# Wide up products split half a unit ahead, the second layer's embedding product in pieces elsewhere, and that layer's gates begun on half of x

## The chip, the cores and the metric

The kernel runs on one core of a Trainium2 chip. Five engines have instruction queues of their own: PE (matrix products; PEld is its loading of weights), DVE (vector), ACT (activation), POOL, and SP, which here only issues transfers. The metric is the time of one execution on the device in microseconds; three executions of the kernel before gave 1404.95 (median), 1403.29 and 1405.65.

## The reference, cut to what matters

256 tokens of width 1024 pass through two layers and then a second block (convolution, sparse attention, pooling, a mixture of 32 experts). The change lies in the second half of each of the two layers, the same for both but for its weights:

```
h = rms_norm(x) * mlp_norm                  # 256 x 1024
x = x + relu(h @ w_up)**2 @ w_down          # w_up 1024 x 4096, w_down 4096 x 1024
e = rms_norm(p[l] @ ple_proj) * ple_norm    # p[l] 256 x 256, ple_proj 256 x 1024
x = x + e * sigmoid(x @ ple_gate)           # ple_gate 1024 x 1024
```

All inputs are float32.

## The kernel before, in words

A float32 product is made of three passes in a shorter format. Each operand is split into a high part and a low part (the rest), and high x high, high x low and low x high are summed in PSUM; low x low is left out. Weights arrive in 2 MB units through a ring of three slots (`ring`), issued by SP in the order of `weight_units`, each when the unit three places before it has been read. ACT copies half a unit to its high part (`split_high`, line 2455, into one of four buffers), and DVE subtracts it from the unit to get the low part (`split_low`, line 1753, in place in the ring). PE waits for the low part.

`feed_forward(l)` exists once per engine and is called for layers 0 and 1.

- **up** (`split_features`): w_up comes in 8 units `("up", l, c)` of 512 columns, each in two halves of 256. For each 128 columns and each of 8 slices of the inner dimension PE makes three products of 256 tokens (line 938), so 48 to a half. Two column blocks fill one PSUM bank of 512. ACT takes a bank with Relu (2438), and DVE squares it (2094), casts it to its high part (2095) and subtracts for the low part (2096). The first unit (`split_first`) is interleaved with the turning of x into h.
- **down** (`split_down`): 8 units, 48 products of 512 columns each; four units make the left half of the output columns (n = 0) and four the right half.
- **gate**: x is turned again by 16 transposes in 4 banks (`("x_gate", l)`), p is turned (`pT`), then come the embedding product (16 products at line 920), its normalisation, and the gate products (96 at line 938) in two units.

What an engine does is in program order on each queue, with semaphores between queues. ACT and DVE interleave the splits for later weights with the taking of results, so where a split stands in their program matters. In the up loop both engines split unit c + 1 whole, then deal with the two banks of unit c.

Of the kernel before, what the change touches and what calls it, by code (L numbers as in the profile page):

```python
# [186 lines left out]
def weight_units(a):  # L187
# [23 lines left out]
    def mlp(l):  # L211
# [6 lines left out]
        units.append((("ple", l), [(grid(0, 2, D), kcn(a["ple_proj"][l]))]))  # L218
# [24 lines left out]
def build(nc, a, out):  # L243
    ctx = ExitStack()
    with ctx:
# [140 lines left out]
        p_tok, pT = blocks(half(40), NT), blocks(half(41), 2)  # L386
        ple_raw, gate_s, ple_squares = (blocks(page(i, 2), NT) for i in (0, 2, 4))
# [125 lines left out]
        turned_high, turned_low = as_parts("turned_high", xn_at, KC * S), as_parts("turned_low", hT_at, KC * S)  # L513
# [358 lines left out]
        def _(pe):  # L872
# [67 lines left out]

            def split_features(name, tag, after=(None, None), first=False, turned_as=None):
# [28 lines left out]
            def split_first(name, tag, turned_as, between):  # L970

                pair = [banks.take(pe, *tag, s) for s in range(2)]

                def column(s, i, ks):
                    high, low_ = half_ready(name, s)
                    m = slice(i * P, (i + 1) * P)
                    for k in ks:
                        a = slice(k * S, (k + 1) * S)
                        if i == 0 and s == 0 and k % 2 == 0:
                            banks.wait_read(pe, *turned_as, k // 2)  # L980
                        last = three_passes(pair[s].ap[:, i * S:(i + 1) * S], high[:, k, m], low_[:, k, m],
                                            turned_high[:, a], turned_low[:, a], True, k == 0, k == KC - 1)
                    return last
# [6 lines left out]
                for s in range(2):  # L990
                    column(s, 1, range(KC)).then_inc(pair[s].full, 1)
                    half_read[(name, s)] = (pair[s].full, pair[s].use + 1)
                read_by(pair[1], *name)

            def split_tokens(name, tag, after=(None, None), turned_as=None):

                pair = [banks.take(pe, *tag, t) for t in range(NT)]
                for s in range(2):
                    high, low_ = half_ready(name, s)
                    for t in range(NT):  # L1000
# [6 lines left out]
                        if s == 1:  # L1007
                            last.then_inc(pair[t].full, 1)
                    if s == 0:
# [376 lines left out]

            def feed_forward(l):
# [20 lines left out]
                for t in range(NT):  # L1408
                    banks.wait_read(pe, "down", l, 0, t)
                turn_some(("x_gate", l), (0, 1))  # L1410
                pe.wait_ge(sem("p_landed"), 16 * (l + 1))
                bank = banks.take(pe, "pT", l)
                transposes([(bank.ap[:, k * S + t * P:k * S + (t + 1) * P], p_tok[:, t, k * P:(k + 1) * P])
                            for k in range(2) for t in range(NT)], bank)
                for t in range(NT):
                    banks.wait_read(pe, "down", l, 1, t)
                turn_some(("x_gate", l), (2, 3))
                if l == 0:

# [8 lines left out]
                banks.wait_read(pe, "pT", l)  # L1428
                w = blocks(weights(pe, "ple", l)[:, 0:2 * D], 2)
                for n in range(2):  # L1430
                    bank = to_tokens(("ple", l, n), w[:, :, n * 512:(n + 1) * 512], pT, 2, 512)
                read_by(bank, "ple", l)
# [4 lines left out]
                split_tokens(("gate", l, 0), ("gate", l, 0), turned_as=("x_gate", l))  # L1437
# [39 lines left out]
            def turn_late():  # L1477
                pe.wait_ge(sem("ple_added"), 2 * NT)
                turn_some(("h_att",), (2, 3))

# [15 lines left out]
            turn_heads("kT", k_tok)  # L1496
            for tag in ("qT", "kT"):
                for c in range(4):
                    banks.wait_read(pe, tag, c)
            attend("att", lambda h: qT[:, h, :], lambda h: kT[:, h, :],  # L1500
                   lambda h, k: v_att[:, k, h * P:(h + 1) * P], "att_prob", prob, probT)
            for c in range(4):
# [206 lines left out]
        def _(dve):  # L1709
# [370 lines left out]
            def feed_forward(l):  # L2080
                for c in range(8):
                    if c < 7:
                        split_low("up", l, c + 1)
                    else:
                        split_low("down", l, 0, 0)
                    if c == 0:
                        scales(2 if l == 0 else 4)
                        step(v.tensor_tensor(rstd2, rstd, rstd, ALU.mult))
                    for i in range(2):
                        banks.wait_read(dve, "up", l, c, i)  # L2090
                        buf = relu[:, (2 * c + i) % 4, :]
                        chunk = 4 * c + 2 * i
                        cols = slice(chunk * S, (chunk + 2) * S)
                        step(v.tensor_tensor(buf, buf, buf, ALU.mult))
                        step(v.tensor_copy(actT_high[:, cols], buf))
                        v.tensor_tensor(act_low(chunk * S, 2 * S), buf, actT_high[:, cols].bitcast(F32), ALU.subtract)\
                            .then_inc(sem("act_ready"), 1)
# [937 lines left out]
```

## Time and profile before

| | before |
|---|---|
| median of three executions | 1404.95 us |
| profiled execution, time | 1403.15 us |
| profiled execution, span | 1401.2 us |
| PE busy | 1190.8 us (85%) |
| DVE busy | 601.7 us (43%) |
| ACT busy | 427.4 us (31%) |
| chain that ended last: PE, DMA, DVE, ACT | 61%, 22%, 5%, 2% |

The chain that ended last goes back from the last instruction, at each step to what released it; a share in it is time that the program's end waited on. The share of busy time is a mean over stages with different limits, so each stage is read for itself. All times below are from the start of the span of the profiled execution.

### The profile page before, as it was taken

The page shows a single profiled execution, that of the slowest core. Times are in us where ns is not written, and L with a number is a line of the kernel's source. Part 1 is how long each engine was busy: PE and PEld are TensorE (multiplying, and loading weights), DVE is VectorE, ACT ScalarE, POOL GpSimd, SP SyncE. Part 2 cuts the span into 40 slices and gives each one's busy share as a digit, 9 for nine tenths or more (in the row PEclk, how much of TensorE's full clock was granted, in tenths as well). Part 3 has the DMA queues.
Part 4 walks back from the last instruction along what each step waited for, and adds up shares of the span by engine and source line. Part 5 has one row for each costly group of instructions (what it writes and reads, how often), then busy time and mean ns, then how long its engine had stood idle before and what let it go on. Part 6 is the DMA issues. An engine that isn't in the chain of part 4 may idle for free.

```text
span 1401.2 us, 19213 instructions
## 1 busy us (share of the span) xinstructions
PE 1190.8 (85%) x8218; PEld 870.0 (62%) x8218; DVE 601.7 (43%) x991; ACT 427.4 (31%) x667; POOL 23.1 (2%) x46
## 2 busy tenths in 40 slices
PE   6999989999999999999999999898763756647566
PEld 6998766699887787599988777654330312213131
DVE  5678634576643666366644548833100101101011
ACT  4653210444433585354432431643010000000001
POOL 4000000000000000000000000000000000000000
PEclk9999999999999999999999999999887867878799
DMA  8353669355554555144554724778999999999996
GB/s 272 133 190 111 209 231 354 130 185 184 199 208 156 203 180 180 61 178 182 182 180 153 243 71 152 270 301 312 427 427 429 427 427 428 429 428 427 429 421 260
DMA packets 103131, 363.30 MB, mean 259 GB/s; under 512 B 7860, under 2 KB 13312, under 8 KB 92176
## 3 DMA queue, kind: packets, MB, share of 16 engines
q1 hardware_dynamic: 100736, 357.64, 66.1%
q0 software_dynamic: 2176, 4.50, 1.1%
q8 instruction: 59, 0.97, 0.3%
q14 instruction: 16, 0.13, 0.0%
q10 hardware_dynamic: 144, 0.07, 0.0%
HBM read 361.13 MB, written 1.05 MB: 258 GB/s over the span
## 4 chain that ended last, share of the span: by engine, by line
PE 61%; DMA 22%; DVE 5%; ACT 2%; issue 1%; SPq 1%; DVEq 0%; ACTq 0%
PE bank L938 33%; DMA arena<-in_exp_w 21%; PE bank L640 7%; PE bank L1052 3%; PE bank L910 3%; PE bank L1245 2%; PE bank L920 2%; PE bank L877 1%; PE bank L1602 1%; DMA ring<-in_exp_w 1%; SPq L2857 1%; PE bank L1274 1%; PE bank L1290 1%; PE bank L1302 1%; DVE low_w L1753 1%
## 5 line engine op out<-in xcount | busy, mean ns | idle before, releaser
L640 PE MATMUL bank<-arena 128*32 128x512 f32 x880 | 186.7, 689 | 73.3 <-DMA arena<-in_exp_w 73.3
L1753 DVE TENSOR_TENSOR low_w<-ring,split_high 128x2048 fp32r<-128x2048 f32 x84 | 189.6, 2288 | 103.9 <-ACT split_high L2455 103.9
L938 PE MATMUL bank<-turned_high,low_w 128*128 128x256 f32 x720 | 204.6, 284 | 0.0
L2455 ACT ACTIVATE split_high<-ring 128x2048 fp32r<-128x2048 f32 x84 | 157.7, 1916 | 136.6 <-DMA ring<-in_w_down 66.9
L640 PE MATMUL bank<-ring,arena 128*32 128x512 f32 x528 | 94.2, 696 | 76.8 <-DMA arena<-in_exp_w 75.7
L938 PE MATMUL bank<-turned_high,split_high 128*128 128x256 f32 x512 | 145.8, 285 | 3.0 <-DVE turned_low L1768 3.0
L938 PE MATMUL bank<-turned_low,split_high 128*128 128x256 f32 x512 | 144.9, 283 | 0.0
L938 PEld LDWEIGHTS bank<-turned_high,low_w 128*128 128x128 f32 x720 | 139.1, 193 | 0.0
L640 PEld LDWEIGHTS bank<-arena 128*32 128x32 f32 x880 | 48.2, 125 | 135.0 <-issue 134.8
L792 DVE TENSOR_TENSOR arena<-arena,bank 128x512 f32<-128x512 f32 x8 | 5.5, 688 | 269.2 <-PE bank L640 241.9
L640 PEld LDWEIGHTS bank<-ring,arena 128*32 128x32 f32 x528 | 26.5, 126 | 140.3 <-issue 139.1
L938 PEld LDWEIGHTS bank<-turned_high,split_high 128*128 128x128 f32 x512 | 98.2, 192 | 3.9 <-issue 3.9
L2438 ACT ACTIVATE arena<-bank 128x512 f32<-128x512 f32 (+1 forms) x85 | 49.3, 593 | 165.7 <-PE bank L938 136.2
L938 PE MATMUL bank<-split_high,actT_high 128*128 128x512 f32 x256 | 99.6, 389 | 0.0
L938 PE MATMUL bank<-low_w,actT_high 128*128 128x512 f32 x256 | 99.6, 389 | 0.0
L938 PEld LDWEIGHTS bank<-turned_low,split_high 128*128 128x128 f32 x512 | 98.3, 192 | 0.5 <-issue 0.5
L841 ACT ACTIVATE arena<-bank 128x512 f32<-128x512 f32 x8 | 4.8, 597 | 237.0 <-PE bank L640 237.0
L938 PE MATMUL bank<-split_high,actT_low 128*128 128x512 f32 x192 | 74.7, 389 | 0.0
L938 PE MATMUL bank<-low_w,turned_high 128*128 128x512 f32 x176 | 68.6, 390 | 0.0
L938 PE MATMUL bank<-split_high,turned_high 128*128 128x512 f32 x160 | 63.4, 396 | 1.5 <-DVE turned_low L1768 1.5
L938 PE MATMUL bank<-turned_high,split_high_in 128*128 128x256 f32 x208 | 60.9, 293 | 3.4 <-DVE small L1805 3.4
L938 PE MATMUL bank<-split_high,turned_low 128*128 128x512 f32 x160 | 62.3, 389 | 0.0
(472 smaller groups left out, 1930.4 us busy)
## 6 DMA issues: line engine op xcount, KB each, us to landing
arena<-in_exp_w SPq DMA_DIRECT2D x51, 2048.0 KB, 23.2
ring<-in_exp_w SPq DMA_DIRECT2D x33, 2048.0 KB, 19.5
ring<-in_w_up SPq DMA_DIRECT2D x16, 2048.0 KB, 9.0
ring<-in_w_down SPq DMA_DIRECT2D x16, 2048.0 KB, 7.8
ring<-in_mod_w SPq DMA_DIRECT2D x12, 2048.0 KB, 8.7
arena<-in_exp_w SPq DMA_DIRECT2D x33, 512.0 KB, 14.2
ring<-in_w_in_ar SPq DMA_DIRECT2D x6, 2048.0 KB, 8.5
ring<-in_w_qkv SPq DMA_DIRECT2D x6, 2048.0 KB, 8.1
```

Of the source, the lines that this page charges most:

```text
L640: last = nc.tensor.matmul(mb[bank][strip(e), :], act[:, k, strip(e)], w[e][:, k, cols], start=(k == 0), stop=(k == n_k - 1), skip_group_ch ...
L877: last = nc.tensor.transpose(dst, src, ident[0:src.shape[0], 0:src.shape[0]])
L910: last = mm(bank.ap[:, i * S:(i + 1) * S], w[:, k, m:m + P], act[:, k, :], start=(k == 0), stop=(k == kcs - 1))
L920: last = mm(bank.ap[:, 0:n], act[:, k, t * P:(t + 1) * P], w[:, k, 0:n], start=(k == 0), stop=(k == kcs - 1))
L938: last = mm(dst, *pair, start=(start and i == 0), stop=(stop and i == 2))
L1052: last = mm(bank.ap[:, :], hT3[:, k, t * P:(t + 1) * P], w[:, k, :], start=(k == 0), stop=(k == KC - 1), skip_group_check=True)
L1245: last = mm(mod_bank.ap[strip, :], cond3[:, k, at:at + STRIP], w[:, k, :], start=(c == 0 and k < 4), stop=(c == MOD_UNITS - 1 and k >= 4), ...
L1274: last = mm(bank.ap[b, at], ab[b, 4 * g + i, 0, b], near_inv[b, 4 * g + i, :], start=True, stop=True)
L1290: last = mm(bank.ap[b, at], near_invT[b, 4 * g + i, :], a_inv[b, 4 * g + i, :], start=True, stop=True)
L1753: v.tensor_tensor(low_of(name, s), half_of(slot(name), name, s), high_of(name, s).bitcast(F32), ALU.subtract).then_inc(sem("split_low"), 1)
L2438: s.activation(dst, src, func, scale=scale).then_inc(bank.freed, 1)
L2455: nc.scalar.activation(high_of(name, s), half_of(slot(name), name, s), ACT.Copy)\
```

## The change

**Up products.** The low and the high part of h now lie behind each other in one tile (`turned_parts`), so one product with the high weights takes both as 512 columns, and a second one with the low weights takes the high part as 256 columns. They go to one bank each 128 columns wide: its left half holds high weights x low h, its right half the other two passes. A bank thus holds one column block, and the two halves of it have to be added: ACT copies the left half to SBUF, DVE adds the right half, does relu and square in one instruction, ACT makes the high part, and DVE subtracts for the low part. The splits in the up loop are made by half units, three halves ahead.

```
+            def both_parts(bank, w_high, w_low, k):
+                low_and_high = blocks(turned_parts, 2)[:, :, k * S:(k + 1) * S]
+                high = turned_high[:, k * S:(k + 1) * S]
+                def by_high():
+                    return mm(blocks(bank.ap, 2), w_high, low_and_high, start=(k == 0), stop=(k == KC - 1),
+                              skip_group_check=True)
+                def by_low():
+                    return mm(bank.ap[:, S:2 * S], w_low, high, start=False, stop=False, skip_group_check=True)
...
 # PE, feed_forward
-                split_first(("up", l, 0), ("up", l, 0), ("h_mlp", l), turn_late)
+                split_first(("up", l, 0), ("h_mlp", l), turn_late)
                 for c in range(1, 8):
-                    split_features(("up", l, c), ("up", l, c))
+                    split_up(("up", l, c))
...
 # DVE, feed_forward
+                def hidden_low(n):
+                    dve.wait_ge(sem("act_high"), 16 * l + n + 1)
+                    v.tensor_tensor(act_low(2 * n * S, 2 * S), relu[:, n % 4, :], actT_high[:, cols].bitcast(F32),
+                                    ALU.subtract).then_inc(sem("act_ready"), 1)
...
+                half_ahead(split_low, 2)
+                for n in range(16):
+                    half_ahead(split_low, n + 3)
...
+                        hidden_low(n - 1)
+                    for m in (2 * i, 2 * i + 1):
+                        bank = banks.read(dve, "up", l, c, m)
+                        dve.wait_ge(sem("up_taken"), 32 * l + 4 * c + m + 1)
+                        v.tensor_tensor(part, part, bank.ap[:, S:2 * S], ALU.add).then_inc(bank.freed, 1)
+                        banks.wait_read(dve, "up", l, c, m)
+                    v.scalar_tensor_tensor(buf, buf, 0.0, buf, ALU.max, ALU.mult).then_inc(sem("act_squared"), 1)
+                    dve.wait_ge(sem("act_squared"), 16 * l + n + 1)
...
 # ACT, feed_forward
+                half_ahead(split_high, 2)
+                for n in range(16):
+                    half_ahead(split_high, n + 3)
+                    if n >= 4 or l:
+                        act.wait_ge(sem("act_ready"), 16 * l + n - 3)
+                    for m in (2 * i, 2 * i + 1):
+                        bank = banks.read(act, "up", l, c, m)
+                        s.activation(relu[:, n % 4, (m % 2) * S:(m % 2 + 1) * S], bank.ap[:, 0:S], ACT.Copy)\
+                            .then_inc(sem("up_taken"), 1)
+                    act.wait_ge(sem("act_squared"), 16 * l + n + 1)
+                    s.activation(actT_high[:, 2 * n * S:2 * (n + 1) * S], relu[:, n % 4, :], ACT.Copy)\
+                        .then_inc(sem("act_high"), 1)
```

On ACT the loop over the halves of layer 0 begins like this before the change (57, 58, 55, 56 are the four buffers of high weights; `arena` is the relu buffer):

```order
L2455 ACTIVATE split_high_57<-ring 128x2048 [waits bank_full7,slot_landed0]
L2455 ACTIVATE split_high_58<-ring 128x2048 [waits bank_full2]
L2438 ACTIVATE arena<-bank 128x512 [waits bank_full1]
L2438 ACTIVATE arena<-bank 128x512 [waits bank_full2]
L2455 ACTIVATE split_high_55<-ring 128x2048 [waits bank_full1,slot_landed1]
L2455 ACTIVATE split_high_56<-ring 128x2048 [waits bank_full2]
L2438 ACTIVATE arena<-bank 128x512 [waits bank_full5]
```

and like this after it, at the same place:

```order
L2537 ACTIVATE split_high_57<-ring 128x2048 [waits bank_full7,slot_landed0]
L2537 ACTIVATE split_high_58<-ring 128x2048 [waits bank_full2]
L2711 ACTIVATE arena<-bank 128x256 [waits bank_full1]
L2711 ACTIVATE arena<-bank 128x256 [waits bank_full5]
L2714 ACTIVATE actT_high<-arena 128x512 [waits act_squared]
L2537 ACTIVATE split_high_55<-ring 128x2048 [waits bank_full5,slot_landed1]
L2711 ACTIVATE arena<-bank 128x256 [waits bank_full2]
L2711 ACTIVATE arena<-bank 128x256 [waits bank_full6]
L2714 ACTIVATE actT_high<-arena 128x512 [waits act_squared]
```

Between two splits of ACT there now stands an instruction that waits for DVE's square of the same half (`act_squared`); before, none of ACT's instructions there waited for that. On DVE the same stretch is, before (low_w is the weights' low part):

```order
L1753 TENSOR_TENSOR low_w_50<-ring,split_high_55 128x8x256 [waits split_high]
L1753 TENSOR_TENSOR low_w_50<-ring,split_high_56 128x8x256 [waits split_high]
L2094 TENSOR_TENSOR arena<-arena 128x512 [waits bank_freed5]
L2095 CAST actT_high<-arena 128x512 [waits dve_step]
L2096 TENSOR_TENSOR actT_low<-arena,actT_high 128x512 [waits dve_step]
L2094 TENSOR_TENSOR arena<-arena 128x512 [waits bank_freed6]
```

and after:

```order
L2172 SCALAR_TENSOR_TENSOR arena<-arena 128x512 [waits bank_freed5]
L1817 TENSOR_TENSOR low_w_50<-ring,split_high_55 128x8x256 [waits split_high,act_squared]
L2148 TENSOR_TENSOR actT_low<-arena,actT_high 128x512 [waits act_high]
L2169 TENSOR_TENSOR arena<-arena,bank 128x256 [waits up_taken,bank_full2]
L2169 TENSOR_TENSOR arena<-arena,bank 128x256 [waits up_taken,bank_full6,bank_freed2]
L2172 SCALAR_TENSOR_TENSOR arena<-arena 128x512 [waits bank_freed6]
L1817 TENSOR_TENSOR low_w_50<-ring,split_high_56 128x8x256 [waits split_high,act_squared]
```

The split of one half (1817) now stands between the square of one half (2172) and the low part, the sums and the square of the next.

**Embedding product of layer 1.** Its weights leave the ring: POOL loads them into `spare` early in layer 0. p is turned in layer 0's gate stage, and four pieces of two products each (`late_ple`) stand after the last turning for the attention's projections, after the turning of its keys, after the attention, and after the turning of h in layer 1. ACT takes each to SBUF.

```
+            def late_ple(n, t):
+                bank = banks.take(pe, "ple", 1, n, t)
+                for k in range(2):
+                    last = mm(bank.ap[:, :], pT[1][:, k, t * P:(t + 1) * P], late_ple_w[:, k, n * 512:(n + 1) * 512],
+                              start=(k == 0), stop=(k == 1))
+                last.then_inc(bank.full, 1)
...
+            pool.dma_start(late_ple_w, kcn(a["ple_proj"][1])).then_inc(sem("p_landed"), 16)
...
+            sp.wait_ge(sem("ple_added"), 4 * NT)
             load_early((1, 1), (1, 2), (1, 3), (2, 0))
```

**Gates of layer 1.** The left half of x is turned after the second of the right half's four down units. The gate products of the first 128 tokens begin on it, and the right half is turned behind them (`middle`).

```
                         split_down(l, n, kb, pair)
+                        if l and n == 1 and kb == 1:
+                            turn_gate_half(0)
...
+                split_tokens(("gate", l, 0), ("gate", l, 0), turned_as=("x_gate", l),
+                             middle=(lambda: turn_gate_half(1)) if l else None)
```

On PE this is, before, the way from the last product of down to the first of the gate (const,x: x turned; const,arena: p turned; ring,arena: embedding product):

```order
L938 MATMUL bank<-low_w_51,actT_high 128x512
L877 MATMUL bank<-const,x 128x128 [waits bank_freed5,bank_freed2,bank_freed1]
...
L877 MATMUL bank<-const,arena 128x128 [waits bank_freed7,p_landed]
L877 MATMUL bank<-const,arena 128x128 x3
L877 MATMUL bank<-const,x 128x128 [waits bank_freed0,bank_freed4,bank_freed3]
...
L920 MATMUL bank<-ring,arena 128x512 [waits bank_freed2,slot_landed0,bank_freed7]
...
L938 MATMUL bank<-split_high_55,turned_high 128x512 [waits split_low,bank_freed5,bank_freed7,bank_freed6]
```

and after, from the last product of down to the second turning:

```order
L944 MATMUL bank<-low_w_51,actT_high 128x512
L944 MATMUL bank<-split_high_55,turned_parts 128x512 [waits split_low,bank_freed2,bank_freed5,bank_freed4]
...
L944 MATMUL bank<-low_w_49,turned_parts 128x512
L883 MATMUL bank<-const,x 128x128 [waits bank_freed6,bank_freed1,bank_freed0]
L883 MATMUL bank<-const,x 128x128 x3
L883 MATMUL bank<-const,x 128x128 [waits bank_freed7]
L883 MATMUL bank<-const,x 128x128 x3
```

The gate products now follow the down products at once, and nothing of the embedding stands between.

## Rows read from the trace of the kernel before

**Rows 1.** The page, part 4: the chain that ended last, by line.

```profile
PE bank L938 33%; DMA arena<-in_exp_w 21%; PE bank L640 7%; PE bank L1052 3%; PE bank L910 3%; PE bank L1245 2%; PE bank L920 2%; PE bank L877 1%; PE bank L1602 1%; DMA ring<-in_exp_w 1%; SPq L2857 1%; PE bank L1274 1%; PE bank L1290 1%; PE bank L1302 1%; DVE low_w L1753 1%
```

**Rows 2.** Chain in order of time: start, us, what; both layers.

```profile
269.96 176.58 PE bank L938 x1128
...
603.16 165.71 PE bank L938 x1080
768.88 7.99 DMA ring<-in_ple_gate
...
782.12 7.13 PE bank L920 x16
789.26 21.81 PE bank L938 x96
```

**Rows 3.** Timeline of PE: start, us, line, out<-in, shapes; up and down.

```profile
299.79 0.28 PE L938 MATMUL bank<-turned_high,low_w 128*128 128x256 f32 x1
...
301.23 0.28 PE L938 MATMUL bank<-turned_high,low_w 128*128 128x256 f32 x1
```

**Rows 4.** The same view: down of layer 1 and the stretch behind it.

```profile
751.69 0.39 PE L938 MATMUL bank<-split_high,actT_high 128*128 128x512 f32 x1
...
752.37 0.39 PE L938 MATMUL bank<-split_high,actT_high 128*128 128x512 f32 x1
...
779.58 1.03 PE L877 MATMUL bank<-const,x 128*128 128x128 f32 x8
780.45 0.60 PE L877 MATMUL bank<-const,arena 128*128 128x128 f32 x4
```

**Rows 5.** Timeline of DVE, first up units of both layers.

```profile
278.81 0.69 DVE L2094 TENSOR_TENSOR arena<-arena 128x512 f32<-128x512 f32 x1
279.54 0.43 DVE L2095 CAST actT_high<-arena 128x512 fp32r<-128x512 f32 x1
280.00 0.69 DVE L2096 TENSOR_TENSOR actT_low<-arena,actT_high 128x512 fp32r<-128x512 f32 x1
280.61 0.68 DVE L2094 TENSOR_TENSOR arena<-arena 128x512 f32<-128x512 f32 x1
...
282.40 4.49 DVE L1753 TENSOR_TENSOR low_w<-ring,split_high 128x2048 fp32r<-128x2048 f32 x2
286.80 0.68 DVE L2094 TENSOR_TENSOR arena<-arena 128x512 f32<-128x512 f32 x1
...
613.30 0.69 DVE L2094 TENSOR_TENSOR arena<-arena 128x512 f32<-128x512 f32 x1
```

**Rows 6.** Timeline of ACT, layer 0's first up units.

```profile
275.99 0.60 ACT L2438 ACTIVATE arena<-bank 128x512 f32<-128x512 f32 x1 [0.20 <-PE bank L938]
278.87 0.60 ACT L2438 ACTIVATE arena<-bank 128x512 f32<-128x512 f32 x1 [2.28 <-PE bank L938]
279.36 3.71 ACT L2455 ACTIVATE split_high<-ring 128x2048 fp32r<-128x2048 f32 x2
```

**Rows 7.** Groups by line and shape: busy us, mean ns | idle before.

```profile
L2455 ACT ACTIVATE split_high<-ring 128x2048 fp32r<-128x2048 f32 x84 | 157.7, 1916 | 136.6 <-DMA ring<-in_w_down 66.9 <-DMA ring<-in_ple_gate 34.4 <-PE bank L1052 21.1
L2798 ACT ACTIVATE xn<-x 128x512 f32<-128x512 f32 x4 | 2.5, 628 | 10.7 <-DVE x L2345 10.7
L1974 DVE TENSOR_TENSOR arena<-bank,const 128x256 f32<-128x256 f32 x8 | 3.3, 416 | 2.7 <-PE bank L1209 2.7
L797 DVE SCALAR_TENSOR_TENSOR arena<-bank,small,arena 128x512 f32<-128x512 f32 x16 | 12.0, 751 | 64.3 <-PE bank L640 50.3 <-PE bank L678 14.0
```

**Rows 8.** Timeline of PE: two places where it stood idle.

```profile
179.40 2.10 PE L1274 MATMUL bank<-arena 64*64 64x64 f32 x38 [2.87 <-issue]
...
603.16 0.36 PE L938 MATMUL bank<-turned_high,split_high 128*128 128x256 f32 x1 [1.49 <-DVE turned_low L1768]
```

**Rows 9.** Windows of 4 us: busy by engine (instructions), granted PE clock, DMA share, GB/s.

```profile
180.00:184.00 4.00, 4.00 (x45) 1.82 (x41) 0.00 (x0) 0.97 (x3) 0.00 (x0) 0.62 0.02 7
...
552.00:556.00 4.00, 3.37 (x20) 2.51 (x19) 3.40 (x20) 3.63 (x13) 0.00 (x0) 1.00 0.97 370
```

More of the change, by code:

```diff
@@ L939, in three_passes, with split_up @@
                 return last
+            def both_parts(bank, w_high, w_low, k):
[6 more added lines that the diff above has]
+                    return mm(bank.ap[:, S:2 * S], w_low, high, start=False, stop=False, skip_group_check=True)
+                if k == 0:
+                    by_high()
+                    return by_low()
+                by_low()
+                return by_high()
+            def split_up(name):
+                for s in range(2):
+                    high, low_ = half_ready(name, s)
+                    for i in range(2):
+                        m = slice(i * P, (i + 1) * P)
+                        bank = banks.take(pe, *name, 2 * s + i)
+                        for k in range(KC):
+                            last = both_parts(bank, high[:, k, m], low_[:, k, m], k)
+                        last.then_inc(bank.full, 1)
+                    half_read[(name, s)] = (bank.full, bank.use + 1)
+                read_by(bank, *name)
             def split_features(name, tag, after=(None, None), first=False, turned_as=None):
@@ L968, in split_features, with split_first @@
                         after[s]()
-            def split_first(name, tag, turned_as, between):
-                pair = [banks.take(pe, *tag, s) for s in range(2)]
+            def split_first(name, turned_as, between):
+                opened = {}
                 def column(s, i, ks):
@@ L990, in split_first, with split_tokens @@
                 for s in range(2):
[L991 to L995, printed above, removed]
+                    column(s, 1, range(KC))
+                    half_read[(name, s)] = (opened[(s, 1)].full, opened[(s, 1)].use + 1)
+                read_by(opened[(1, 1)], *name)
+            def split_tokens(name, tag, after=(None, None), turned_as=None, middle=None):
                 pair = [banks.take(pe, *tag, t) for t in range(NT)]
@@ L1008, in split_tokens @@
                             last.then_inc(pair[t].full, 1)
+                        if middle and s == 0 and t == 0:
+                            middle()
                     if s == 0:
@@ L1385, in _, with turn_p @@
                 out_piece("w_out", n, t, range(4, KC))
+            def turn_p(l):
+                pe.wait_ge(sem("p_landed"), 32 * (l + 1) - 16 * l)
+                bank = banks.take(pe, "pT", l)
+                transposes([(bank.ap[:, k * S + t * P:k * S + (t + 1) * P], p_tok[:, t, k * P:(k + 1) * P])
+                            for k in range(2) for t in range(NT)], bank)
+            def late_ple(n, t):
[3 more added lines that the diff above has]
+                              start=(k == 0), stop=(k == 1))
+                last.then_inc(bank.full, 1)
             def feed_forward(l):
@@ L1407, in feed_forward @@
                         split_down(l, n, kb, pair)
[L1408 to L1417, printed above, removed]
+                        if l and n == 1 and kb == 1:
+                            turn_gate_half(0)
                 if l == 0:
+                    turn_gate_half(0)
+                    turn_p(l)
+                    turn_gate_half(1)
                     banks.wait_read(pe, "mod")
@@ L1426, in feed_forward @@
                     last.then_inc(bank.full, 1)
[L1428 to L1432, printed above, removed]
+                    banks.wait_read(pe, "pT", l)
+                    w = blocks(weights(pe, "ple", l)[:, 0:2 * D], 2)
+                    for n in range(2):
+                        bank = to_tokens(("ple", l, n), w[:, :, n * 512:(n + 1) * 512], pT[0], 2, 512)
+                    read_by(bank, "ple", l)
                 def turn_early():
@@ L2656, in feed_forward @@
                     take_highs(("h_att",), (0, 1), norm_weight)
+                    evacuate(pT[1], ACT.Copy, "pT", 1)
                 take_gate(1)
```

133 lines of the change are left out of this document (79 added, 54 removed).

## Prediction

> **What bounds the kernel now.** I read the page's chain of waits first, by line [rows 1]: the three-pass products at line 938 are 33% of the path that sets the end; expert weights follow with 21%, and the next PE line has 7%. Then the chain in order of time [rows 2]. The reader is to see two long unbroken pieces of PE, 176.58 us in layer 0 and 165.71 us in layer 1, and after the second one three steps one behind the other: 7.99 us of waiting for gate weights, 7.13 us of the embedding product, 21.81 us of gate products. The timeline of PE gives the size of one product: in up, twelve of 256 columns in 1.44 us, 0.120 us each [rows 3]; in down, three of 512 columns in 0.68 us, 0.2267 us each [rows 4]. 744 x 0.120 + 384 x 0.2267 = 176.3 us, which is the first piece: up and down run on PE without a gap. So a saving on PE there counts in full, as long as what feeds PE keeps its pace. ACT's and DVE's timelines [rows 5, 6, 7] show that feeding; on them the change decides.
>
> Before the change PE's half unit of up (48 products) takes 48 x 0.120 = 5.76 us. DVE's work for it is 2.20 (a split, half of 286.80 - 282.40) + 0.73 + 0.46 + 0.61 (start to start, 278.81 to 280.61) = 4.00 us [rows 5], ACT's is 1.92 + 0.63 = 2.5 us [rows 6, 7]. Neither waits for a result of the other in the middle of a half, so both keep up.
>
> **Up, on PE.** Three products of 0.120 = 0.360 us become one of 512 columns and one of 256: 0.2267 + 0.120 = 0.3467 us. 13.3 ns saved x 512 pairs in two layers = 6.8 us. A half unit then takes 16 x 0.3467 = 5.55 us. That the wide product takes its 512 columns in two stretches has no row; if it cost as much as two narrow ones, the half would take 5.76 us as before.
>
> The trace has 0.120 and 0.2267 us, which is 13.3 ns above the columns divided by 2.4 per ns in both sizes [rows 3, 4]. The Trainium skill (TensorE: Matmul & The Clock Gate, section Back-to-back issue gap) puts that excess at about 2.5 ns; by it a dropped product would be worth 2.5 x 512 = 1.3 us and not 6.8. The row decides, and the sum keeps 6.8 us.
>
> **Up, between ACT and DVE.** This is the step on which the forecast rests. The order rows of the change show that ACT's high copy of half n waits for DVE's square of half n, and that ACT's next split (half n + 4) stands behind that copy. On DVE the low part of those weights stands ahead of the low part of h, the sums and the square of half n + 1. Both queues run in order, so one square leads to the next by a closed chain of steps, none beside another: hand-over 0.04 (278.81 + 0.69 to 279.54) [rows 5]; high copy 0.52 (the nearest row is 0.63 for SBUF to SBUF at 512 columns [rows 7], less 0.11 by which ACT's next instruction starts before the end of the one ahead, 278.87 + 0.60 to 279.36 [rows 6]); split on ACT 1.92 [rows 7]; hand-over 0.04; split on DVE 2.20; low part of h 0.61 (280.00 to 280.61) [rows 5]; two sums of 0.46 (0.416 for one of 256 columns with a bank [rows 7], and a hand-over); square 0.75 (the nearest scalar_tensor_tensor of 512 columns [rows 7]). Sum 7.00 us for each half, against PE's 5.55. The loop and not PE then sets the pace. Bounds: 6.65 us with every hand-over at nothing and the sums at 0.36; 7.4 us with 0.1 us more at each of four hand-overs.
>
> What it costs. In layer 0 DVE is free for the first results at 278.81 [rows 5], so the first square ends at 278.81 + 0.92 + 0.75 = 280.48, and the fifteenth 14 loops later, 378.48. The last half needs no split any more: high copy, low part, sums, square and three hand-overs, 2.99 us, 381.47. Behind its high copy (0.56) come ACT's split of the first half of the second down unit (1.92), a hand-over, and DVE's (2.29): 386.28. Before, PE began that unit at 269.96 + 744 x 0.120 + 10.88 = 370.12 (48 x 0.2267 = 10.88 a unit) [rows 2, 4]. So down is 16.2 us late in layer 0. Seen from PE: it has about 4 us in hand at half 4, loses 1.45 a half, waits from half 7 on, and waits once more, 4.6 us, ahead of the second down unit. In layer 1 DVE begins at 613.30 [rows 5], 0.50 later by a piece of the embedding that ACT now takes there: first square 615.47, same steps, 721.27 against 603.16 + 89.28 + 10.88 = 703.32, 17.95 us late. Together **+34.1 us**, the 6.8 us of PE swallowed in it. One tenth of a us in the loop is 28 x 0.1 = 2.8 us; with the bounds +24 to +45. From there down takes as long as before: splits alone cost DVE 2 x 2.20 of 10.88 us a unit.
>
> **Embedding product of layer 1.** In the chain of before 7.13 us go with it (counted below). What is added: the turning of p in layer 0's gate stage, 4 transposes, 0.44 us (half of the 0.87 between the first and the second row of the stretch behind down [rows 4]); four pieces of 2 products, 2 x 0.4456 = 0.89 us each (7.13 / 16 [rows 2]); and a copy of 0.5 us on ACT for each. Two pieces lie where PE waits (for one, 1.49 us at 603.16 [rows 8]). I count the turning and two short waits around the attention for +1.8; the bounds are 0, all covered, and 4 x 0.89 + 0.44 + 0.6 = 4.6, none covered. POOL's load is early in layer 0, long ahead, and the ring loses one unit, which moves the gate weights forward.
>
> SP's early loads of the experts now also wait for the end of layer 1's gate. They stand behind the last ring loads on that queue, which wait for about the same moment, so I price this at 0.
>
> **Gate of layer 1.** From the end of down to the end of the gate products now: 779.58 to 789.26 + 21.81 = 811.07, 31.49 us [rows 2, 4]. After: one turning of x moved into down, 0.87, the other among the gate products, 0.87, and 21.81: 23.55. **-7.9 us**. What would be late next is the gate's first unit; with the embedding unit gone it takes the slot released one unit (10.88 us) sooner, and the wait of 7.99 ends at 776.87 [rows 2], so it lands near 766, ahead of need. DVE's low part of x for the left half is made within down, where it has slack.
>
> **Clock.** Before, the clock stood at 0.62 over the 4 us behind one pause of 2.87 us of PE, while a window of 4 us with PE busy for 3.37 was granted 1.00 [rows 8, 9]. The pause of 4.6 us ahead of the second down unit is longer than the first, in each layer: (1 - 0.62) x 4 = 1.5 us each, **+3** (0 to 6). The pauses of 1.45 us in 7.00 leave PE busy 79%, near the 84% of the second row; I count nothing for them.
>
> **Sum.** 34.1 + 1.8 - 7.9 + 3.0 = +31.0 on the profiled execution's 1403.15: 1434.2. That execution is 1.8 us below the median of the runs, so I say **1435**. Everything behind layer 1 is released by the events ahead of it, so the shift passes to the end. Adding the bounds, not all at once on one side, the forecast alone reaches 1421 to 1450.
>
> DVE's hand-overs carry a part of that. With a wait between two of DVE's instructions the rows show 0.73 from start to start, without one 0.61, same shape [rows 5]. The Trainium skill (VectorE: DVE Perf Modes, section The DRAIN you can't avoid) says that a semaphore between DVE operations costs nothing beyond the drain that is there anyway; with three of them at 0.12 less the loop would be 6.64 us and the time about 1425. The rows speak against it, and I keep 7.00.
>
> **Rivals.** (A) The loop does not set the pace, PE stays the bound: -6.8 - 7.9 + 1.8 = -12.9, 1392 by the median. For it: by plain sums DVE has 2.20 + 0.61 + 0.92 + 0.75 = 4.48 us a half and ACT 1.92 + 0.52 and two copies from a bank, each under the 0.60 of a bank twice as wide [rows 6], at most 3.6; both are below 5.55. Against it: the order rows. It decides from a loop of about 5.6 us down: in layer 0, 14 loops must give back the 16.2 us and the 3.4 us saved on PE, 1.4 each. No row makes the loop that short. 7%. (B) The clock falls in the pauses of up as well: a half then costs PE 16 x 0.667 = 10.7 us, more than the loop, and each such half adds 3.7. If every second of the 20 stalled halves is hit, +37, about 1472. For it: PE pauses in every half, 0.62 after one pause [rows 9]. Against: the window with 3.37 of 4 at full clock. 7%. (C) The gate's part is not saved, because x's left half or the gate weights are late in their turn: +7.9, 1443. For it: DVE is late there when it comes out of up; against: that half of x is summed two down units (21.8 us) ahead of its turning. 5%. (D) The change of up is too small to see: PE waits only ahead of down, once in each layer, and the gate's -7.9 cancels it, 1404; this takes a loop of about 6.0 us (34.1 - 28 x 1.0 = 6.1, + 1.8 - 7.9 = 0). 2%.
>
> **How the numbers follow.** Forecast 79%, 1421 to 1450 for itself; C lies within that. With A, D and B left out mostly, 1420 to 1450 holds some 8 in 10. A measurement of this kernel tells about 0.2% from no change, 2.8 us. Faster is A, with a share for unknowns of the same sign: 0.08; within 0.2% is D: 0.03; slower is the rest: 0.89.
>
> **What the profile after would show.** Right: between 290 and 380 us DVE's squares 7.0 us apart; PE waiting about 1.45 us a half on DVE's low part of the weights, from the seventh or eighth half on, and 4 to 5 us ahead of the second down unit; ACT's high copy waiting on DVE's square and the split right behind it; products of up 0.227 and 0.120 us. In layer 1 the gate products directly behind down, no wait for gate weights in the chain, about 23.5 us to the last of them. Wrong: squares 5.5 us apart and PE without gaps in up (A); a clock near 0.6 within up (B); a pause between down and gate (C). The forecast as a whole would be wrong if ACT's copy did not wait for DVE for as long as the order says, or if a step of the loop is much shorter than its nearest row.

## The result, and the profile after

| | before | after |
|---|---|---|
| median | 1404.96 us | 1437.18 us (1432.17 to 1439.9, four executions) |
| ratio | | 1.0227, 95% interval 1.0195 to 1.0259 |
| profiled execution: time, span | 1403.15, 1401.2 us | 1439.03, 1436.8 us |

The forecast was 1435, 1420 to 1450. The after page, part 4, by line, has the three-pass products (now line 944) at 19% of the path, where line 938 had 33% [rows 1]. ACT's splits (2537) and DVE's sums and squares of up (2169, 2172) have come into the path. The products of up are now at lines 953 (512 columns, high weights) and 957 (256 columns, low weights), and neither line is among those shown:

```profile
PE 48%; DMA 21%; DVE 10%; ACT 7%; issue 6%; SPq 1%; DVEq 0%; ACTq 0%
DMA arena<-in_exp_w 20%; PE bank L944 19%; PE bank L646 7%; ACT split_high L2537 4%; PE bank L1092 3%; PE bank L916 3%; PE bank L1285 2%; PE bank L883 2%; DVE arena L2169 2%; DVE low_w L1817 2%; DVE arena L2172 2%; PE bank L1666 1%; PE bank L926 1%; DVE actT_low L2148 1%; ACT arena L2711 1%
```

Timeline of DVE in up of layer 0 (start, us, line, operation; in brackets the idle time ahead and what ended it):

```profile
294.20 0.69 DVE L2172 SCALAR_TENSOR_TENSOR arena<-arena 128x512 f32<-128x512 f32 x1
297.47 2.29 DVE L1817 TENSOR_TENSOR low_w<-ring,split_high 128x2048 fp32r<-128x2048 f32 x1 [2.57 <-ACT split_high L2537]
299.68 0.68 DVE L2148 TENSOR_TENSOR actT_low<-arena,actT_high 128x512 fp32r<-128x512 f32 x1
300.28 0.87 DVE L2169 TENSOR_TENSOR arena<-arena,bank 128x256 f32<-128x256 f32 x2
301.18 0.69 DVE L2172 SCALAR_TENSOR_TENSOR arena<-arena 128x512 f32<-128x512 f32 x1
```

and of ACT over the same loop:

```profile
294.93 0.63 ACT L2714 ACTIVATE actT_high<-arena 128x512 fp32r<-128x512 f32 x1 [4.00 <-DVE arena L2172]
295.46 1.90 ACT L2537 ACTIVATE split_high<-ring 128x2048 fp32r<-128x2048 f32 x1
```

The two are to be read as one ring: square at 294.20, copy at 294.93, ACT's split at 295.46, DVE's split at 297.47, low part at 299.68, sums at 300.28, next square at 301.18. From square to square 6.98 us; of the 28 rounds of the two layers 27 took 6.97 or 6.98 us, and one took 7.34. In a round DVE stands idle for 2.57 us and ACT for 4.00, each waiting for the other; neither is short of time. What PE waits for, over both layers up to the attention block behind them (line, what for: us in total, times, longest):

```profile
PE bank L953 <- DVE low_w L1817: 14.7, 14, 1.1
PE bank L944 <- DVE low_w L1817: 13.2, 6, 4.2
PE bank L953 <- DVE arena L2169: 4.0, 1, 4.0
```

Fourteen waits of about 1.1 us in up, two of 1.2 in each layer in the first down unit, and one of 4.2 in each layer ahead of the second. The forecast was 1.45 and 4.6; the profile counts a product of 512 columns as busy for 0.40 us though the next follows after some 0.23, and that hides part of each wait. Before, PE had none of these: its products ran on in one piece [rows 2]. The chain in order of time, long pieces of layers 0 and 1:

```profile
386.90 77.85 PE bank L944 x336
...
742.13 57.60 PE bank L944 x240
800.60 24.50 PE bank L944 x108
825.97 19.07 PE bank L944 x84
```

The last three pieces are down and gate of layer 1 with only the two turnings between them: the 7.99 us of waiting for gate weights and the 7.13 of the embedding product [rows 2] are gone from the chain. The two do not add up to a saving. In the 7.99 us, up to 776.87, it was ACT's split that waited; PE still worked on the last down unit, up to the first turning at 779.58 [rows 4]. What PE is spared is the embedding product, the turning of p and 0.2 us of waiting. This saving is swallowed by the two late starts, 386.90 and 742.13. Before, the second down unit began at 370.21 and 703.41 (the prediction's sums have 370.12 and 703.32):

```profile
370.21 0.39 PE L938 MATMUL bank<-split_high,actT_high 128*128 128x512 f32 x1
...
703.41 0.39 PE L938 MATMUL bank<-split_high,actT_high 128*128 128x512 f32 x1
```

### The profile page after: what moved, and what is told of

The parts are those of the page before. It is cut to its first block, busy times and chain, and to the rows that moved or that the text cites. A ratio compares the mean times of both kernels' runs of the same rounds, so it can differ in the third digit from the quotient of the medians.

```text
span 1436.8 us, 18383 instructions
## 1 busy us (share of the span) xinstructions
PE 1199.5 (83%) x7706; PEld 845.2 (59%) x7706; DVE 613.2 (43%) x1023; ACT 445.3 (31%) x731; POOL 23.9 (2%) x47
## 4 chain that ended last, share of the span: by engine, by line
PE 48%; DMA 21%; DVE 10%; ACT 7%; issue 6%; SPq 1%; DVEq 0%; ACTq 0%
DMA arena<-in_exp_w 20%; PE bank L944 19%; PE bank L646 7%; ACT split_high L2537 4%; PE bank L1092 3%; PE bank L916 3%; PE bank L1285 2%; PE bank L883 2%; DVE arena L2169 2%; DVE low_w L1817 2%; DVE arena L2172 2%; PE bank L1666 1%; PE bank L926 1%; DVE actT_low L2148 1%; ACT arena L2711 1%
## 5 line engine op out<-in xcount | busy, mean ns | idle before, releaser
L953 PE MATMUL bank<-turned_parts,split_high 128*128 128x512 f32 x512 | 181.7, 403 | 18.8 <-DVE low_w L1817 14.7
L957 PE MATMUL bank<-turned_parts,low_w 128*128 128x256 f32 x512 | 133.4, 281 | 1.5 <-DVE turned_parts L1832 1.5
L953 PEld LDWEIGHTS bank<-turned_parts,split_high 128*128 128x128 f32 x512 | 93.6, 189 | 42.0 <-DVE low_w L1817 19.8
L957 PEld LDWEIGHTS bank<-turned_parts,low_w 128*128 128x128 f32 x512 | 97.3, 190 | 7.7 <-issue 2.8
L944 PE MATMUL bank<-split_high,turned_parts 128*128 128x512 f32 x320 | 99.3, 392 | 0.0
L944 PE MATMUL bank<-turned_parts,split_high_in 128*128 128x256 f32 x416 | 78.1, 290 | 2.9 <-DVE small L1869 2.9
L944 PEld LDWEIGHTS bank<-turned_parts,split_high_in 128*128 128x128 f32 x416 | 66.5, 197 | 3.6 <-DVE low_w L1817 3.3
L944 PE MATMUL bank<-low_w,turned_parts 128*128 128x512 f32 x176 | 68.6, 390 | 0.0
L944 PEld LDWEIGHTS bank<-split_high,turned_parts 128*128 128x128 f32 x320 | 59.8, 188 | 13.3 <-issue 1.1
L944 PEld LDWEIGHTS bank<-split_high,actT_high 128*128 128x128 f32 x256 | 49.2, 192 | 25.5 <-issue 12.2
L944 PE MATMUL bank<-turned_parts,low_w 128*128 128x256 f32 x208 | 59.7, 287 | 0.0
```

Source lines behind the costliest of these rows:

```text
L944: last = mm(dst, *pair, start=(start and i == 0), stop=(stop and i == 2))
L953: return mm(blocks(bank.ap, 2), w_high, low_and_high, start=(k == 0), stop=(k == KC - 1), skip_group_check=True)
L957: return mm(bank.ap[:, S:2 * S], w_low, high, start=False, stop=False, skip_group_check=True)
```

## The experiments

Each differs from the changed kernel in one thing, or, where it says "with the copy later", from the kernel of the first experiment. Ratios are set against runs of the kernel before on the same chip; a difference "by the ratios" is a difference of two of them times 1404 us.

**The copy one step later.** ACT's high copy of half n - 1, with its wait for the square, becomes a function `hidden_high` and is made behind the next split:

```diff
...
                 for n in range(16):
                     half_ahead(split_high, n + 3)
+                    if n:
+                        hidden_high(n - 1)
...
-                    act.wait_ge(sem("act_squared"), 16 * l + n + 1)
-                    s.activation(actT_high[...], relu[:, n % 4, :], ACT.Copy).then_inc(sem("act_high"), 1)
+                hidden_high(15)
```

> Same instructions as the changed kernel; on ACT the high copy of half n stands behind the next split instead of ahead of it. Loop theory (the closed chain square, copy, split on ACT, split on DVE, sums, square of 7.0 us sets the pace of up): the chain is cut, the longest loop left is DVE's own 4.5 us a half, below PE's 5.6; PE runs up without a gap, the wait ahead of the second down unit goes, and so does the pause of the clock; 6.8 us fewer on PE, 7.9 us fewer in the gate, some 3.4 us more for the embedding pieces (as read from the changed kernel's trace): about 1394, 1390 to 1398. Rival (work theory: DVE and ACT have too much to do in up, or the products with two operands side by side slow the engines down, whatever the order): stays at 1430 to 1440.

Measured: 1394.59 us, ratio 0.9932 (0.9914 to 0.9949). The waits of PE for low_w in up and down, 27.9 us in all, are down to one of 0.2:

```profile
PE bank L953 <- DVE arena L2169: 1.5, 1, 1.5
PE bank L953 <- DVE low_w L1817: 0.2, 1, 0.2
```

The same instructions in another order are 43 us faster. The loop theory holds; the work theory falls.

**The copy made on DVE** (in place of ACT's, behind the square):

```diff
                     dve.wait_ge(sem("act_squared"), 16 * l + n + 1)
+                    v.tensor_copy(actT_high[:, 2 * n * S:2 * (n + 1) * S], buf).then_inc(sem("act_high"), 1)
```

> The changed kernel with the high copy made by DVE behind its square instead of by ACT. Loop theory: no chain from the square back to ACT's splits is left; DVE's own work is 4.5 + 0.46 = 4.9 us a half, below PE's 5.6: 1394, 1390 to 1399, the same as with the copy later. Rival (work theory): DVE has more to do, so up gets slower still: 1440 to 1455.

Measured: 1395.96 us, ratio 0.9939 (0.9916 to 0.9961), as with the copy later. More work on the busier engine, and 41 us less: it is the order and not the load.

**The loop made longer, and shorter.** First, the copy twice:

```diff
+                    step(s.activation(actT_high[...], relu[:, n % 4, :], ACT.Copy))
                     s.activation(actT_high[...], relu[:, n % 4, :], ACT.Copy).then_inc(sem("act_high"), 1)
```

> The changed kernel, with ACT's high copy in up made twice (the second waits for the first). Loop theory: each loop is longer by one copy and its hand-over, 0.6 to 0.75 us, 28 loops: +17 to +21, 1454 to 1458, and DVE's squares 7.6 to 7.7 us apart. Rival (work theory): ACT has 3.5 of 7 us free in each half, nothing changes: 1435 to 1440, squares 7.0 apart.

Then DVE's low part of h taken out of the ring:

```diff
+                    if n:
+                        hidden_low(n - 1)
                     half_ahead(split_low, n + 3)
...
-                    else:
-                        hidden_low(n - 1)
```

> The changed kernel with one step moved on DVE: the low part of h of half n stands ahead of DVE's split for half n + 4 instead of behind it, so it is made while DVE waits for ACT's split and is no part of the closed chain any more. Loop theory: the loop is shorter by its 0.61 us, 6.4 us, still above PE's 5.6, so the loss shrinks but does not go: 28 x 0.61 = 17 us less, 1418 to 1422, squares 6.4 us apart. Rival (any relief of the order lets PE set the pace, as with the copy later): 1393 to 1400. Rival (the wait for ACT is the whole of it and DVE's order is without effect): 1437.

Squares of the kernel with two copies, and of the one with the low part ahead:

```profile
287.73 0.69 DVE L2172 SCALAR_TENSOR_TENSOR arena<-arena 128x512 f32<-128x512 f32 x1
...
295.37 0.69 DVE L2172 SCALAR_TENSOR_TENSOR arena<-arena 128x512 f32<-128x512 f32 x1
```

```profile
291.10 0.69 DVE L2172 SCALAR_TENSOR_TENSOR arena<-arena 128x512 f32<-128x512 f32 x1
292.56 0.69 DVE L2148 TENSOR_TENSOR actT_low<-arena,actT_high 128x512 fp32r<-128x512 f32 x1 [0.77 <-ACT actT_high L2714]
294.30 2.29 DVE L1817 TENSOR_TENSOR low_w<-ring,split_high 128x2048 fp32r<-128x2048 f32 x1 [1.04 <-ACT split_high L2537]
...
297.41 0.69 DVE L2172 SCALAR_TENSOR_TENSOR arena<-arena 128x512 f32<-128x512 f32 x1
```

| loop | median | ratio |
|---|---|---|
| 6.31 us | 1415.33 us | 1.0091 (1.0075 to 1.0107) |
| 6.98 us (changed kernel) | 1437.18 us | 1.0227 (1.0195 to 1.0259) |
| 7.64 us | 1456.12 us | 1.0380 (1.0349 to 1.0412) |

The forecast's 28 loops give 18 to 19 us for each of the two steps of 0.66 and 0.67; measured were 19 and 22 from the medians, 21 and 19 by the ratios. The kernel with the shorter loop came out below its range of 1418 to 1422. Its loop is shorter by 0.67 and not by 0.61 us: the low part took 0.60 in the changed kernel (299.68 to 300.28), and DVE's split now begins 1.93 us behind the start of ACT's (292.37 to 294.30) where it was 2.01. In the profile the stretch behind layer 1's pause was 1.6 us shorter as well (56.02 us for 240 products). The rivals of both kernels fall.

**The up products as before the change**, with the pieces and the early gates kept (the functions `split_first`, `split_features` and the loops of ACT and DVE in up are those of before):

> The changed kernel with the up products, their splits and their results as before the change; embedding in pieces and early gates stay. Loop theory: all of the loss lies in up, so what is left is the gate's -7.9 and the pieces' +3.4: about 1400.5, 1398 to 1403. Rival (the loss or a good part of it comes from the pieces, the early turnings or the later start of the expert loads): above 1407.

Measured: 1399.85 us, ratio 0.9969 (0.9954 to 0.9983). So the two other parts together gain 4.4 us by the ratio, and all of the loss is up's.

**The pause filled.** 18 products on PE behind the first down unit, at first into the down sums themselves:

```diff
                         split_down(l, n, kb, pair)
+                        if n == 0 and kb == 0:
+                            for i in range(18):
+                                mm(pair[0].ap, actT_high[:, 0:P], actT_high[:, 0:512], start=False, stop=False)
```

> The changed kernel with 18 products of 512 columns more (18 x 0.2267 = 4.1 us) on PE in each layer, in the pause ahead of the second down unit; they add into the down sums, so the output is another. Clock theory: the pause of 4.2 us costs, beyond itself, the slow products behind it, 1.7 us in layer 0 and 3.2 us in layer 1 (240 products in 57.60 us where 54.4 were due); with PE kept busy there the granted clock stays at 1.00 and the end comes 4.9 us earlier: about 1432. Rival (the slow products have another cause, or the fill delays PE by as much as it saves): 1435 to 1441, and products of 0.43 us behind the pause as before.

The whole took 2454.79 us, against the 1432 expected. The added products change the values that reach the later block, and there the kernel took the other branch of `If(crowded > SLOTS_OF)` (some expert gets more than 32 tokens), in which every expert works on all tokens: its products at lines 592 and 600 are 39% and 18% of the chain, and the changed kernel has none at these lines. So only the stretch up to the gate can be read (1.4 and 2.9 us less behind the two pauses). A second kernel has the fill in a bank of its own:

```diff
+                        if n == 0 and kb == 0:
+                            fill = banks.take(pe, "fill", l)
+                            for i in range(18):
+                                last = mm(fill.ap, actT_high[:, 0:P], actT_high[:, 0:512], start=True, stop=True)
...
+                            last.then_inc(fill.freed, 1)
```

> The changed kernel with 18 products of 512 columns more (4.1 us) on PE in each layer in the pause ahead of the second down unit, now into a bank of their own that nobody reads, so the output is the reference's and the experts' work the same. Clock theory: as in the first filled run the granted clock stays at 1.00 behind the pause, which was worth 1.4 us in layer 0 and 2.9 us in layer 1 from the second down unit to the end of down and gate: 1432 to 1434. Rival: the slow products are given back later, 1436 to 1438.

Measured: 1428.0 us, ratio 1.0175 (1.0156 to 1.0193), below the 1432 to 1434 expected. Windows of 4 us of the changed kernel behind its two pauses (busy us and instructions of PE, PEld, DVE, ACT and POOL, then the granted clock, DMA share and GB/s):

```profile
386.00:390.00 4.00, 3.10 (x8) 2.49 (x9) 4.00 (x3) 3.83 (x3) 0.00 (x0) 0.57 1.00 378
742.00:746.00 4.00, 3.87 (x9) 3.13 (x10) 4.00 (x2) 3.06 (x2) 0.00 (x0) 0.50 0.75 289
746.00:750.00 4.00, 4.00 (x14) 3.11 (x14) 2.59 (x2) 0.00 (x0) 0.00 (x0) 0.71 0.01 4
```

and of the filled one:

```profile
385.00:389.00 4.00, 3.83 (x18) 3.11 (x17) 4.00 (x3) 3.19 (x2) 0.00 (x0) 1.00 0.82 310
...
739.00:743.00 4.00, 3.88 (x18) 3.23 (x18) 4.00 (x2) 3.06 (x2) 0.00 (x0) 1.00 0.79 300
```

The chain pieces of the filled one, to be read against 77.85 and 57.60 us:

```profile
385.25 76.45 PE bank L944 x336
...
739.12 54.69 PE bank L944 x240
```

1.4 + 2.9 = 4.3 us: the clock term is shown, and in these executions it was 4.3 where 3 was forecast. The median fell by more, 9.2 us (by the ratios 7, give or take 5). The two profiled spans differ by 9.2 us too, and 4.9 of them lie where no fill stands. The last piece ahead of layer 0's up begins at 261.85 us without the fill and at 260.19 with it. The stretch from the last gate product to the end is 591.8 us without the fill and 588.5 with it; it was 590.1 before the change and 590.9 with the copy later. That spread of some 3 us is not explained here.

**Products narrow again**, with the copy later:

```diff
-                    return mm(blocks(bank.ap, 2), w_high, low_and_high, start=(k == 0), ...)
+                    for i in range(2):
+                        last = mm(bank.ap[:, i * S:(i + 1) * S], w_high, low_and_high[:, i, :], ...)
```

> The kernel with the copy later, each wide up product made as two of 256 columns again (the left half of a bank is then not cleared by its own first product, so the output may be another). By the rows (0.120 us for 256 columns, 0.227 for 512): 512 products saved are worth 6.8 us where PE sets the pace, so 1400 to 1401. By the smaller figure of the Trainium skill (TensorE: Matmul & The Clock Gate, section Back-to-back issue gap; 2.5 ns a product, 1.3 us): 1396. Rival (in up something else sets the pace by now): no change, 1394.6.

Measured: 1399.89 us, ratio 0.9968 (0.9955 to 0.9982), against 0.9932: 5 us, give or take 3. In the chains, first narrow, then wide, each layer's up is taken from the start of the piece at line 1094 or 1092, the last ahead of it, to the first long piece of down:

```profile
260.23 3.44 PE bank L1094 x8
358.41 87.07 PE bank L944 x384
...
595.75 3.44 PE bank L1094 x8
...
695.85 65.31 PE bank L944 x288
```

```profile
262.88 3.44 PE bank L1092 x8
358.49 87.06 PE bank L944 x384
...
595.79 3.44 PE bank L1092 x8
...
693.66 65.31 PE bank L944 x288
```

98.18 against 95.61 us and 100.10 against 97.87: the wide products save 2.57 + 2.23 = 4.8 us, 9.4 ns each. The forecast's 13.3 ns was too much. The Trainium skill (TensorE: Matmul & The Clock Gate, section Back-to-back issue gap) gives 2.5 ns above the columns divided by 2.4 per ns for a product by itself; the estimate from it, 1.3 us, would have been too little.

**The pieces left out**, with the copy later (`late_ple` and `take_ple(1, ...)` not called; layer 1's embedding is then missing from the output, and its norm reads the weights instead):

> The kernel with the copy later, without the four pieces of layer 1's embedding product and without ACT's copies of them (the embedding of layer 1 is left out of the output; the norm reads the weights instead). Reading of the traces: the pieces cost 2.8 us up to layer 1's first up unit and a part of the 1.5 us of waiting for a bank: 2.8 to 4.3 less than with the copy later, about 1391. As priced in the prediction (0.9 us a piece, most of them covered): 1.4 less, 1393.

Measured: 1391.23 us, ratio 0.9916 (0.9899 to 0.9934), 2.2 us less than with them by the ratios (give or take 3.5), 3.4 by the medians: the times alone do not tell it. In the traces, from the last piece ahead of layer 0's up to the long piece of down of layer 1 (the first and the last row of the chains above): 259.01 to 685.51, 426.50 us, without pieces; 262.88 to 693.66, 430.78, with them; so 4.3 us, with PE as the bound. The two rows without pieces:

```profile
259.01 3.44 PE bank L1092 x8
...
685.51 65.30 PE bank L944 x288
```

**The norm ahead of the last piece's copy**, with the copy later:

```diff
-                if l:
-                    take_ple(1, 1, 1)
...
                 norm(2 if l == 0 else 4, blocks(page(8, 2), NT))
+                if l:
+                    take_ple(1, 1, 1)
```

> The kernel with the copy later, and ACT's copy of the last embedding piece of layer 1 put behind the squares of the norm instead of ahead of them. Reading of the traces: that copy, which waits for the piece's products, holds up the norm and with it the first two splits by about 0.9 us and makes PE wait 1.5 us for a bank in the first up unit; so 0.9 to 1.5 us less than with the copy later alone: 1393 to 1394. Rival (PE's product of that piece is what is late, not the copy): no change, 1394.6.

Measured: 1393.89 us, ratio 0.9938 (0.992 to 0.9956). From the same two points it is 260.01 to 690.04, 430.03 us, 0.75 less than 430.78: the direction is that of the reading, but the time can't be told from the copy later alone. Both beat the kernel before by 9 us by the ratios.

## Why the prediction was right, step by step

By the two profiled executions (span 1436.8 - 1401.2 = 35.6 us):

| step | forecast | measured | from |
|---|---|---|---|
| ahead of up | 0 | +0.6 | 261.85 against 261.29 |
| up, layer 0 | +16.2 | +16.1 | 386.90 - 370.21 - 0.6 |
| clock, layer 0 | +1.5 | +1.4 | 77.85 - 76.45 |
| embedding | +2.3 (1.8, and 0.5 in layer 1) | +3.5 | 634.93 - 613.30 = 21.63, less the 18.1 above |
| up, layer 1 | +17.45 | +17.1 | 742.13 - 703.41 - 21.63 |
| clock, layer 1 | +1.5 | +2.9 | 57.60 - 54.69 |
| gate, layer 1 | -7.9 | -7.65 | 102.91 - 2.9 - 107.66 |
| behind the gate | 0 | +1.6 | 591.76 - 590.13 |

102.91 and 107.66 us are the times from the second down unit of layer 1 to the end of the last gate product (845.04 and 811.07). 634.93 is DVE's first sum of layer 1, 613.30 its first square before. No run shows that the first and the last row are effects of the change. The start of the last piece ahead of layer 0's up lay between 259.0 and 262.9 us in the profiles of the kernels here, though the experiments change nothing ahead of it, and the last row lies within the 3 us of spread named above.

*The loop* was right to 0.02 us: 7.00 forecast from the durations of neighbouring instructions, 6.98 measured. Step by step, from start to start in the rows above, it was right to 0.06: square and hand-over 0.73 (0.79 forecast), high copy 0.53 (0.52), ACT's split and hand-over 2.01 (1.96), DVE's split 2.21 (2.20), low part 0.60 (0.61), sums 0.90 (0.92). The small misses cancel, and that much of the last digit is luck. Two sums beside it are not made of the terms named for them: the lower bound adds up to 6.72 us and not 6.65, and the last half, with three hand-overs of 0.04, to 2.92 and not 2.99; neither moves the forecast itself by more than 0.2 us. That PE's products in up are faster than forecast or slower doesn't matter there, which is why the wide product's saving, 4.8 and not 6.8 us, did no harm to the sum: the ring swallowed it. The rival rule on DVE's hand-overs (6.64 us) would have given about 1425, which lies outside what was measured.

*The embedding* was mis-sized. I took a piece for two instructions, 0.89 us. The 16 instructions of the 7.13 us were eight products with two instructions each, so a piece has four:

```profile
621.95 1.88 PE L1438 MATMUL bank<-spare 128*128 128x512 f32 x4
```

It takes twice what I priced, and ACT's copy of it stood ahead of the norm. So the step cost 3.5 us where 2.3 was said, and 4.3 where PE sets the pace. (Section "The kernel before" has the same slip: its 16 products at line 920 are eight.)

*The clock* was right in layer 0. In layer 1 the products stayed at the slower level for 6 us (0.50, then 0.71 in the windows) and not for 4, after a pause of the same 4.2 us. In up, with PE waiting in each half, the clock stayed at 1.00, and the nothing that was counted for it was right. In the kernel with two copies it was otherwise. PE needs 16 x 0.351 = 5.62 us a half, so there it pauses for 7.64 - 5.62 = 2.0 us in each, where the changed kernel has 6.98 - 5.62 = 1.4, and the clock of up did fall. Windows of 20 us in up of layer 0, the changed kernel first, then two copies:

```profile
330.00:350.00 20.00, 16.65 (x93) 13.82 (x92) 12.11 (x15) 8.94 (x12) 0.00 (x0) 1.00 0.51 186
```

```profile
340.00:360.00 20.00, 17.83 (x90) 15.04 (x91) 10.86 (x15) 9.62 (x13) 0.00 (x0) 0.91 0.30 106
```

Its squares still came 7.64 us apart: the ring, not PE, set the pace, and hid the slow products.

*Not foreseen:* at the start of up in layer 1 PE waits 4.0 us for a bank (2169), since DVE comes late to the first sums there. Nothing in the table is left over for it, as PE has to wait for the ring later anyway: layer 1 has fewer waits for low_w in up (6 against 8). The granted clock was 0.81 and 0.76 in the windows of 4 us from 640 us on, behind this wait.

The measured column sums to 35.6 us, against 31.0: the clock in layer 1, the pieces and the stretch behind the gate make most of the difference. The +1.6 behind the gate is not explained. The profiled execution lies 1.9 us above the median, and by the medians it is 32.2.

*Rivals.* (A) is what the two cures made of the kernel: 1392 was given for it, 1394.6 and 1396 measured; the difference is the pieces and the 2 us less of the wide products. (C) and (D) did not occur. (B) did not occur in the changed kernel; with two copies the clock fell in up, but the ring was the longer.

## What to carry to other kernels

When work is interleaved on two in-order queues, follow one result round through both: if each engine's next look-ahead step stands behind a wait for the other's last result, the round trip, not the busier engine, sets the pace wherever it is longer than what the engine they feed needs (here 6.98 us against some 5.6), and neither engine's busy share shows it. The cure is one line: issue the look-ahead work ahead of the wait. A product dropped on PE is worth its time only after that.

## What was not expected of the hardware

A pause of PE of 4.2 us cost 1.4 us of slow products in layer 0 and 2.9 in layer 1. Against the filled kernel's 76.45 and 54.69 us, the kernel with the shorter loop lost 1.6 and 1.3 us behind pauses of 3.6 (78.04 and 56.02 us), and the one with two copies 2.4 and 1.6 behind pauses of 5.6 and 3.9 (78.86 and 56.27). So the place does not decide it, nor in these six cases the pause's length alone; what does stays open. Behind the second pause of the changed kernel, products of 512 columns started 0.43 us apart (lower level, 1.2 GHz) and later 0.227 (2.4 GHz):

```profile
743.12 0.63 PE L944 MATMUL bank<-low_w,actT_high 128*128 128x512 f32 x1
743.55 0.63 PE L944 MATMUL bank<-split_high,actT_high 128*128 128x512 f32 x1
...
750.14 0.40 PE L944 MATMUL bank<-split_high,actT_low 128*128 128x512 f32 x1
750.37 0.39 PE L944 MATMUL bank<-low_w,actT_high 128*128 128x512 f32 x1
```

With PE kept at work through the pause the granted clock stayed at 1.00 and none of this was lost.

A product of 512 columns in two stretches and one of 256 behind it take 0.351 us (the 4.8 us from 512 pairs of 0.360), 4 ns more than the rows of the two sizes apart. No run tells whether the two stretches or the change of size from one product to the next cost that.
